# Adding up the squares of h on GpSimd instead of VectorE in the two output projections of a decoder trunk

**Trace summary.** The page is one execution under the profiler, slowest core; times in us unless marked ns, Lnnn a source line. Parts: engine busy times, 40 slices in busy tenths (PEclk is TensorE's granted clock), DMA queues, the critical chain, the costliest instruction groups (busy, mean ns, idle before and its releaser), DMA issues.

```text
span 1904.1 us, 32334 instructions
## 1 busy us (share of the span) xinstructions
PE 1892.9 (99%) x12505; PEld 1691.7 (89%) x12505; DVE 1422.0 (75%) x1646; ACT 837.2 (44%) x1130; POOL 506.7 (27%) x401
## 2 busy tenths in 40 slices
PE   9999999999999999999999999999999999999998
PEld 7889998888877899998888999998888789999887
DVE  6669994478966899998446899996446599999623
ACT  5434452245445544445224444444235564444423
POOL 1224421102914044432010344331011015444100
PEclk9999999999999999999999999999999999999999
DMA  6333333344221233333334433323351133333321
GB/s 201 110 111 95 105 89 101 91 135 138 89 75 45 69 109 110 103 95 96 102 95 144 122 110 92 107 82 116 97 202 45 45 89 110 100 99 99 123 99 67
DMA packets 313985, 195.78 MB, mean 103 GB/s; under 512 B 18543, under 2 KB 304896, under 8 KB 313394
## 3 DMA queue, kind: packets, MB, share of 16 engines
q1 hardware_dynamic: 309872, 181.76, 33.0%
q10 hardware_dynamic: 3138, 9.79, 1.5%
q0 software_dynamic: 896, 3.16, 0.5%
HBM read 188.23 MB, written 6.46 MB: 102 GB/s over the span
## 4 chain that ended last, share of the span: by engine, by line
PE 86%; DVE 6%; POOL 3%; DMA 2%; ACT 1%; issue 1%; SPq 0%; ACTq 0%; DVEq 0%; POOLq 0%
PE ps L734 27%; PE ps L736 27%; PE ps L735 27%; POOL tri L3575 1%; POOL tri_tmp L3573 1%; DMA raw<-in_ffn_w_gate_up 1%; DVE w_lo L2398 1%; DVE k L3066 1%; PE ps L1545 1%; PE ps L1573 1%; DVE w_lo L2506 1%; DVE hid_lo L2741 0%; PE ps L983 0%; PE ps L973 0%; ACT w_hi L1648 0%
## 5 line engine op out<-in xcount | busy, mean ns | idle before, releaser
L734 PE MATMUL ps<-x_hi,w_hi 128*128 128x256 f32 (+1 forms) x1774 | 568.2, 320 | 1.8 <-DVE w_lo L2506 1.6
L736 PE MATMUL ps<-x_hi,w_lo 128*128 128x256 f32 (+1 forms) x1774 | 560.1, 316 | 0.0
L735 PE MATMUL ps<-x_lo,w_hi 128*128 128x256 f32 (+1 forms) x1774 | 560.0, 316 | 0.0
L734 PEld LDWEIGHTS ps<-x_hi,w_hi 128*128 128x128 f32 x1774 | 338.3, 191 | 28.1 <-issue 5.3
L736 PEld LDWEIGHTS ps<-x_hi,w_lo 128*128 128x128 f32 x1774 | 338.2, 191 | 21.8
L735 PEld LDWEIGHTS ps<-x_lo,w_hi 128*128 128x128 f32 x1774 | 338.4, 191 | 19.8 <-issue 0.7
L2398 DVE TENSOR_TENSOR w_lo<-raw,w_hi 128x2048 fp32r<-128x2048 f32 (+1 forms) x99 | 213.7, 2159 | 145.8 <-ACT w_hi L1648 145.8
L1648 ACT ACTIVATE w_hi<-raw 128x2048 fp32r<-128x2048 f32 (+2 forms) x100 | 163.9, 1639 | 337.6 <-PE ps L736 337.0
L1718 ACT ACTIVATE w_hi<-sums 128x1024 fp32r<-128x1024 f32 (+1 forms) x153 | 161.3, 1054 | 255.4 <-PE ps L736 127.6
L734 PE MATMUL ps<-t_x,w_hi 128*128 128x256 f32 x912 | 258.9, 284 | 0.0
L3481 POOL TENSOR_TENSOR hid<-gate_up 128x512 f32 (+1 forms) x88 | 158.8, 1805 | 375.6 <-DVE sums L2501 212.9
(11 more groups left out here) (396 smaller groups left out, 2908.5 us busy)
## 6 DMA issues: line engine op xcount, KB each, us to landing
raw<-in_ffn_w_gate_up SPq DMA_DIRECT2D x174, 512.0 KB, 5.0
raw<-in_ffn_w_down SPq DMA_DIRECT2D x48, 384.0 KB, 4.0
raw<-in_ffn_w_down SPq DMA_DIRECT2D x48, 320.0 KB, 3.3
raw<-in_gdn_w_in SPq DMA_DIRECT2D x26, 512.0 KB, 4.8
raw<-in_ffn_w_down SPq DMA_DIRECT2D x20, 512.0 KB, 4.4
raw<-in_w_out SPq DMA_DIRECT2D x16, 512.0 KB, 4.5
raw<-in_kv_w SPq DMA_DIRECT2D x12, 512.0 KB, 4.4
raw<-in_mem_w_kv SPq DMA_DIRECT2D x8, 512.0 KB, 4.1
```

Of the source, the lines that this page charges most:

```text
L734: nc.tensor.matmul(dst, hi, xh, start=first, stop=False)
L735: nc.tensor.matmul(dst, hi, xl, start=False, stop=False)
L736: return nc.tensor.matmul(dst, lo, xh, start=False, stop=last)
```

**Old kernel.**

| | before |
|---|---|
| median of 3 runs | 1906.71 us (1905.96 to 1906.74) |
| the profiled execution's own time | 1906.48 us |
| its span in the profile | 1904.1 us |
| granted TensorE clock, mean | 0.999 of full speed |
| TensorE (PE) busy | 1892.9 us, 99% |
| VectorE (DVE) busy | 1422.0 us, 75% |
| ScalarE (ACT) busy | 837.2 us, 44% |
| GpSimd (POOL) busy | 506.7 us, 27% |

**Reference program.**

```python
def rmsnorm(x, gain):
    x32 = x.astype(jnp.float32)
    y = x32 * lax.rsqrt(jnp.mean(x32 * x32, axis=-1, keepdims=True) + EPS)
    return (y * gain.astype(jnp.float32)).astype(x.dtype)

for l in range(DEPTH):
    h = h + 0.5 * swiglu(rmsnorm(h, ffn1_norm[l]), ffn1_w_gate_up[l], ffn1_w_down[l])
    u = rmsnorm(h, mix_norm[l])
    ...
    h = h + jnp.concatenate([main, mem_out], axis=-1) @ w_out[l]
    h = h + 0.5 * swiglu(rmsnorm(h, ffn2_norm[l]), ffn2_w_gate_up[l], ffn2_w_down[l])
```

**Change tried.** VectorE's add of a square is taken out of both output projections: eight adds in each, of which one stood in each `feed_pair`, one at the start of the second to the fourth pair, and one in `whole_step` of the following up projection. GpSimd makes the eight adds in the same order, with the `add_square` that it has for the down projections. Its sum of weight blocks, which stood directly behind the clearing of `square_sum`, now stands between the fourth and the fifth add. Nothing else moves.

```diff
-            def add_square(name, c):
-
-                done = KT * sums_before[name] + c
-                dve.wait_ge(sq_ready, done + 1)
-                if c == 0:
-                    dve.wait_ge(sum_zero, sums_before[name])
-                else:
-                    dve.wait_ge(sum_ready, done)
-                nc.vector.tensor_tensor(square_sum[:], square_sum[:], gate_up[:, c % 2, 0, :],
-                                        ALU.add).then_inc(sum_ready, 1)
-
             def feed_pair(name, kk):
...
                 t_two()
                 t_four_three()
-                add_square(name, 2 * kk)
                 t_lo()
...
                         second_sum(name, u, 1, by=3)
-                        add_square(fed_by[name], KT - 1)
                         first_sums(1)
...
                             cut_lo(u + 4)
-                        if n:
-                            add_square(name, 2 * n - 1)
                         feed_pair(name, n)
                 elif name == "wout1":
...
                             cut_lo(u + 4)
-                        if n:
-                            add_square(name, 2 * n - 1)
                         feed_pair(name, n)
...
                 elif kind == "wout":
                     clear_sum(name)
-                    pool.wait_ge(evac, first_group[name] + 1)
-                    first_sum(u + KT // 2, 1, None, by=3)
+                    for c in range(KT):
+                        if c == KT - 4:
+                            pool.wait_ge(evac, first_group[name] + 1)
+                            first_sum(u + KT // 2, 1, None, by=3)
+                        add_square(name, c % 2, c)
```

**Forecast.** TensorE was taken as never idle in the first projection, VectorE's chain of waits as the bound in the second, with at most about 1.9 us to win. 1906.7 - 1.2 (2 x 0.60) = 1905.5 us, between 1904.2 and 1907.0.

**Outcome.** New time over old: 1.0056, so slower.

The changed kernel takes 1917.27 us (median of 6 runs, 1915.84 to 1920.16) against 1906.55 us before: 10.7 us more, a ratio of 1.0056 with a 95% interval of 1.0045 to 1.0066. It became slower by 0.56%; about 1905.5 us had been forecast.

What follows compares the result with a forecast made beforehand.

Steps and rivals of the forecast that it cites:

- the possible collision: Weight cut of 128x2048 beside a GpSimd sum: 0.21 us more each; two not hidden on the chain unlikely but possible.
- The adds of squares on the chain of waits: Second output projection: two odd-column adds between a weight cut and the next pair, 0.60 us each, 1.2 us off.
- the last add: VectorE's last add of a square stands behind the sums that GpSimd waits for, so off the chain: 0 us.
- square buffers free: GpSimd needs about 2.9 us a pair, pairs come some 9 us apart, so ScalarE should find its square buffer free.
- The even adds: Second output projection: they lie in time in which VectorE waits for ScalarE's rounding anyway, so 0 us.
- VectorE has slack: First output projection: TensorE has no idle time, so what VectorE saves there is slack, 0 us.
- The strongest way to the other side: Slower end: 16 GpSimd adds each stretch a VectorE instruction by 0.21 us, 3.4 us; about 1911 us; slower 0.04.
- a late sum of squares: Part of the slower end at about 1911 us: TensorE gets the sum late at both seams; expected in time.

**Why the prediction was wrong.**

**The main cause.** Each moved add on GpSimd held the VectorE instruction that stood beside it, one that reads two inputs from SBUF. All 16 moved adds met such an instruction: the two differences of columns (`t_f`) that VectorE makes for each pair of tiles went from 0.48 us each to 1.51 and 1.40 us, 1.95 us a pair and 15.6 us over eight pairs, more than VectorE won by giving up its adds. The changed kernel took 1917.27 us against 1906.55 us. That the reads of the adds do it is shown by two runs: adds on GpSimd whose results nobody uses, with VectorE keeping its own, made the kernel 9.9 us slower; settings to a constant in place of the adds, which keep GpSimd busy for about as long but read nothing, left the differences at 0.48 us and the kernel at 1904.48 us against 1906.0 us. That the held instruction needs two inputs in SBUF rests on rows alone; no run changed where an input lies.

**The step that failed.** The forecast saw the possible collision, but priced it from one weight cut on VectorE that took 2.49 us beside a GpSimd sum and 2.28 us alone, as 0.21 us for each collision, held even two of them for unlikely, and put nothing for them into its sum. Measured were sixteen collisions of 0.97 us each. The rows' start times show how the price came out too low. In the kernel before:

```profile
1540.07 1.30 POOL L3460 TENSOR_TENSOR sums<-raw 128x512 f32<-128x512 f32 x1 [59.59 <-DMA raw<-in_ffn_w_gate_up]
...
1539.89 1.22 DVE L3294 TENSOR_TENSOR h<-ps,h 128x1024 f32<-128x1024 f32 x1
1541.02 2.49 DVE L2398 TENSOR_TENSOR w_lo<-raw,w_hi 128x2048 fp32r<-128x2048 f32 x1
```

GpSimd's sum ended at 1541.37 us, and the instruction ahead of the cut at 1541.11 us; the cut could only meet the last 0.26 us of the sum, and lost 0.21 us. So 0.21 us was the remainder of a sum, not the price of a collision. In the run with settings in place of adds the same sum and the same cut met for longer (the line numbers are that run's own):

```profile
1539.93 1.30 POOL L3458 TENSOR_TENSOR sums<-raw 128x512 f32<-128x512 f32 x1 [0.94 <-DMA raw<-in_ffn_w_gate_up]
...
1540.40 2.97 DVE L2399 TENSOR_TENSOR w_lo<-raw,w_hi 128x2048 fp32r<-128x2048 f32 x1
```

The instruction ahead of the cut ended there at 1540.48 us and the sum at 1541.23 us, so they shared 0.75 us, and the cut lost 0.69 us. A collision at its full price stood in the kernel before, too, in the second up projection: VectorE's product `gate_up<-gate_up,rstd` took 0.68 us alone and 1.78 us beside a product on GpSimd.

```profile
1575.99 0.68 DVE L2724 TENSOR_TENSOR gate_up<-gate_up,rstd 128x512 f32<-128x512 f32 x1
1579.58 1.78 DVE L2724 TENSOR_TENSOR gate_up<-gate_up,rstd 128x512 f32<-128x512 f32 x1
...
1579.40 1.42 POOL L3481 TENSOR_TENSOR hid<-gate_up 128x512 f32<-128x512 f32 x1 [4.42 <-ACT gate_up L1868]
```

In the first rows the instruction ahead of the cut, `h<-ps,h`, ran beside the same sum for most of its length and lost nothing (1.22 us, as elsewhere): it reads one input from PSUM, so just one from SBUF. So both the price and the case that costs nothing could be read from the trace before. The Trainium skill, "SBUF — State Buffer", section "Who interferes with whom", states it in its own terms: VectorE's second read goes through a port that GpSimd uses too, and "A DVE instruction with two SBUF inputs contends with a GpSimd instruction that reads SBUF", not with one that only writes. This case's runs agree: 1.51 and 1.40 us beside adds, 0.48 us beside settings, 1.22 us with one input in PSUM. The section "Summary: rules for kernel authors" of the same page of the Trainium skill says that the second one to issue is blocked until the first has finished. The trace agrees nearly: a difference that shared 1.23 us with an add took 1.03 us longer.

**That the collisions are no accident** was the other half of the miss. The moved add and the difference of a pair come from the same event: ScalarE squares the two tiles of a pair right after it has rounded the pair's high part, and VectorE goes on to that pair's differences in the same microsecond. Since the work is the same for each pair, all eight pairs collide alike (the first difference of a pair took 1504 ns at least and 1518 ns at most).

**What was right.** The adds of squares on the chain of waits did come off it, 2 x 0.60 us in the second projection. With settings in place of the adds, that is without the hold, the stages are 0.3 and 1.0 us shorter than before, near the 0 and 1.2 us that were forecast. That the second is so near is partly luck: besides the 1.2 us, the cut no longer lost 0.2 us in the old place, it lost 0.7 us in the new one, and 0.3 us came from the last add. The forecast had counted that one as 0 because it stands behind the sums that GpSimd waits for; but VectorE's last add ran beside GpSimd's next sum of weight blocks, which took 1.59 us with it and 1.27 us without. ScalarE found its square buffers free (the two squares of a pair still take 1.14 us together), and TensorE has no wait for the sum of squares. The even adds had indeed filled a wait for ScalarE: with them gone, that wait of VectorE went from 0.31 to 0.91 us.

**Why 15.6 us of hold became 10.2 us.** In the second projection VectorE stood on the chain of waits all the time. There 4 x 1.95 us of hold, 0.85 us more for the low part of the differences (`t_x`, L2466, 1.81 us and not 0.96) that met GpSimd's sum of weight blocks, less 2 x 0.60 us for adds on the chain and 0.21 us for the weight cut that no longer met that sum, make 7.2 us. The sum beside that low part, which began at 1549.43 us:

```profile
1549.13 1.29 POOL L3443 TENSOR_TENSOR sums<-raw 128x512 f32<-128x512 f32 x1 [1.23 <-DMA raw<-in_ffn_w_gate_up]
```

From VectorE's first addition to h to its first cut for the up projection it took 41.64 us and not 34.44 us, 7.2 us more. The way on to the first gate sum got 0.3 us shorter, which leaves 6.9 us. In the first projection VectorE had waited 3.1 us for TensorE and what follows it (0.45 + 0.79 + 0.80 + 1.04 us). These four waits are gone, and a new one of 0.6 us for ScalarE stands where the add at the start of the fourth pair had stood, so 2.5 us of the hold fell into waits. Three adds at the start of pairs are gone too: 7.8 - 1.8 - 2.5 = 3.5 us, and 3.35 us were measured over the same way. The forecast had said of this projection that TensorE is never idle there and that VectorE has slack; the hold used that slack up, and 3.0 us of waits of TensorE for VectorE appeared. With the adds moved in the second projection alone the kernel took 1913.79 us against 1906.0 us, and its first stage the same 51.80 us as before.

**The strongest way to the other side**, as the forecast named it, was this mechanism with a wrong size, 16 x 0.21 = 3.4 us; the rest of its 1911 us was a late sum of squares, for which TensorE did not wait. The hold was 0.97 us for each add.

**What to carry to other kernels.**

Before work is moved from VectorE to GpSimd, look at what VectorE does at the moment in which the moved work will run, not at how idle GpSimd is: if those instructions read two operands from SBUF, the two engines take turns, and here an add of 0.6 us moved over cost VectorE 0.97 us, most of the time for which GpSimd's add ran. Work on GpSimd that only writes, or that stands beside VectorE instructions with an operand in PSUM, was free here. And a single stretched instruction in a profile is a price only when the overlap in its start and end times is known.

**What the runs showed of the hardware.**

In the changed kernel the two engines alternated: while both had work waiting, one add of GpSimd (from 1544.92 us), one VectorE difference (1545.23), the next add (1546.61) and the next difference (1546.78) followed each other, and neither engine ran its two in a row. Each add waits for the one before it, which leaves 0.15 us between them; no run shows adds without this gap. GpSimd is held in its turn: the add that began beside VectorE's last low part ahead of the differences (`x_lo`, 1544.63 to 1545.32 us) took 1.54 us, the next 1.29 us.

An add of a tile to itself took GpSimd 1.04 us at the least, an add of two tiles 1.28 us at the least.

TensorE's granted clock fell for a while behind the new waits: in the changed kernel, from 1564 to 1576 us, after a wait of 2.5 us that ended at 1565.8 us, and ahead of and behind the one of 2.4 us that ended at 1572.8 us (us, busy times as above, granted clock in the third column from the right):

```profile
1564.00:1568.00 4.00, 2.17 (x10) 2.17 (x11) 3.93 (x5) 1.96 (x4) 2.34 (x2) 0.71 0.00 0
1568.00:1572.00 4.00, 2.35 (x10) 1.69 (x9) 2.99 (x4) 2.31 (x3) 0.34 (x1) 0.86 0.00 0
1572.00:1576.00 4.00, 3.20 (x13) 3.06 (x14) 3.42 (x5) 1.53 (x2) 1.28 (x1) 0.57 0.01 2
```

A mean of 0.57 lies between the two levels, 1.2 and 2.4 GHz, near the lower; behind both waits matmuls of 256 columns started 0.21 us apart and not 0.12 us. It cost nothing up to the first gate sum: from VectorE's first cut for the up projection to its first gate sum the changed kernel took 14.09 us (1570.92 to 1585.01), and so did the run with settings in place of adds (1555.84 to 1569.93), whose clock stayed at 1.00 over this way. The kernel before took 14.40 us.
